# A hybrid decoder step: whole memory projections between window-attention units, one semaphore for the caches, one for the sinks, and an earlier first mask

**Trace summary.** One profiled execution on the slowest core, in us unless ns is written; L12 is line 12 of the kernel. 1 busy time (PEld: TensorE's weight loads), 2 busy tenths in 40 slices (PEclk: granted clock), 3 DMA queues, 4 the chain that ended last, 5 costly groups with the idle time before them and its releaser, 6 DMA issues. The chain is left out here.

```text
span 2199.0 us, 33910 instructions
## 1 busy us (share of the span) xinstructions
PE 2093.6 (95%) x12934; PEld 1894.5 (86%) x12934; DVE 1641.5 (75%) x3051; ACT 772.3 (35%) x1237; POOL 559.6 (25%) x354
## 2 busy tenths in 40 slices
PE   8999978979999899999999999999989999999998
PEld 7998868868865699999999999999977777878776
DVE  5636657657143522899999979999979888898898
ACT  4335431232241132232234444444433333333332
POOL 0000042000000000031211125555536555665530
PEclk9999979989999999999999999999999999999999
DMA  5223210051343040486775758888899999999993
GB/s 164 78 97 112 82 45 1 31 186 58 120 144 129 13 154 1 135 293 226 269 242 196 246 171 334 336 333 334 337 367 385 387 387 377 387 388 386 385 367 120
DMA packets 223216, 483.75 MB, mean 220 GB/s; under 512 B 12015, under 2 KB 137199, under 8 KB 221446
## 3 DMA queue, kind: packets, MB, share of 16 engines
q1 hardware_dynamic: 177030, 314.56, 40.3%
q0 software_dynamic: 46080, 167.79, 21.0%
HBM read 423.29 MB, written 58.36 MB: 219 GB/s over the span
## 5 line engine op out<-in xcount | busy, mean ns | idle before, releaser
L2879 PE MATMUL ps<-v_high_low,gated_high_low 128*128 128x512 f32 x2304 | 534.0, 393 | 24.2 <-ACT gated_high_low L2947 21.8
L2879 PEld LDWEIGHTS ps<-v_high_low,gated_high_low 128*128 128x128 f32 x2304 | 433.5, 189 | 124.5 <-ACT v_high_low L2945 26.0
L2483 PE MATMUL ps<-x_high_low,u_high_low 128*128 128x384 f32 x1024 | 355.6, 347 | 0.2 <-ACT u_high_low L2549 0.2
L2484 PE MATMUL ps<-x_high_low,u_high_low 128*128 128x384 f32 x1024 | 345.0, 337 | 0.0
L2600 POOL DMA_INDIRECT scores<-peer_u,kept x64 | 95.1, 1486 | 781.3 <-DVE kept L2720 604.7
L2971 POOL DMA_INDIRECT outputs<-peer_v,kept x138 | 247.1, 1790 | 179.5 <-DVE kept L2988 146.5
L2558 ACT ACTIVATE kept<-ps 128x384 f32<-128x384 f32 x128 | 62.9, 491 | 407.9 <-PE ps L2488 407.9
L2488 PE MATMUL ps<-x_high_low,u_high_low 128*128 128x384 f32 x1024 | 204.7, 341 | 0.0
L2483 PEld LDWEIGHTS ps<-x_high_low,u_high_low 128*128 128x128 f32 x1024 | 192.5, 188 | 0.5 <-ACT u_high_low L2549 0.5
L2484 PEld LDWEIGHTS ps<-x_high_low,u_high_low 128*128 128x128 f32 x1024 | 192.8, 188 | 0.0
L3051 DVE TENSOR_TENSOR v_high_low<-raw_v,v_high_low 128x1024 fp32r<-128x1024 f32 x120 | 146.1, 1218 | 52.4 <-ACT v_high_low L2945 52.4
(11 more groups left out here) (453 smaller groups left out, 4257.7 us busy)
## 6 DMA issues: line engine op xcount, KB each, us to landing
experts<-peer_u SPq DMA_DIRECT2D x63, 1024.0 KB, 7.4
raw_v<-peer_v SPq DMA_DIRECT2D x60, 1024.0 KB, 15.1
hidden<-kept SPq DMA_DIRECT2D x64, 384.0 KB, 4.4
gates<-scores SPq DMA_DIRECT2D x12, 2048.0 KB, 9.5
first_hidden<-hidden SPq DMA_DIRECT2D x16, 768.0 KB, 16.8
outputs<-gates SPq DMA_DIRECT2D x16, 768.0 KB, 13.4
outputs<-hidden SPq DMA_DIRECT2D x16, 768.0 KB, 15.8
first_gates<-gates SPq DMA_DIRECT2D x15, 768.0 KB, 14.2
```

The costliest lines, as they stand in the source:

```text
L2483: pe.matmul(o, utr[:, b, HI, k], xr[:, HI, k, 0:DN], start=(k == 0), stop=False)
L2484: pe.matmul(o, utr[:, b, HI, k], xr[:, LO, k, 0:DN], start=False, stop=False)
L2879: ins = pe.matmul(bank(c, 2 * t + h), gr[:, slot, x, DN * b + P * t:DN * b + P * t + P], vr[:, slot, y, D * b + 512 * h:D * b + 512 * h + ...
```

**Starting point.**

- median of 3 runs: 2201.09 us (2199.09 to 2201.19)
- the profiled execution: time / span: 2201.09 us / 2199.0 us
- busy share of the span: TensorE, VectorE, ScalarE, GpSimd: 95%, 75%, 35%, 25%
- window phase in the trace: about 175 to 281 us
- TensorE busy in 200 to 220, 220 to 240, 240 to 260 us: 20.00, 17.39, 20.00 us
- granted TensorE clock in the same stretches: 1.00, 0.98, 0.93

**Task.**

```python
# prompt: blocks of 128 queries see their own and the preceding 128 keys
s = jnp.einsum('bnqhgd,bnkhd->bnhgqk', qb, kb) * ATT_HEAD_DIM ** -0.5
p = sink_softmax(jnp.where(valid, s, NEG_INF), sinks)   # the learned sink joins max and sum
o = jnp.einsum('bnhgqk,bnkhd->bnqhgd', p, vb)
# sample: the same over 128 cached keys and values and the 4 new ones
kk = jnp.concatenate([past_k, k], 1); vv = jnp.concatenate([past_v, v], 1)
# memory keys and values, used by the cross attention of a later phase
mk = (mem @ w_ck).reshape(B, M, X_HEADS, X_HEAD_DIM)
mv = (mem @ w_cv).reshape(B, M, X_HEADS, X_HEAD_DIM)
```

**Patch.** The keys and values of the cache share one semaphore, and TensorE waits for all four transfers before it turns the cached keys. The five sink transfers share one semaphore, and the first mask waits for all five. VectorE's first mask moves ahead of the last two low parts of the memory, ScalarE's first exponentials move ahead of the sample's copies. Memory blocks 1, 2, 3 and 4 run whole after the values of units 0, 1, 3 and 5, and the weight splits of VectorE and ScalarE follow that plan.

```diff
--- before.py
+++ after.py
@@ -518,7 +518,7 @@
 
 
 
-BESIDE = range(1, 5)
+MEM_AFTER = {0: 1, 1: 2, 3: 3, 5: 4}
 
 
 def row_scales(c):
@@ -561,7 +561,7 @@
     params_in, nco_stored = c.sem("delta_params_in"), c.sem("new_conv_rows_stored")
     small_act, small_dve = c.sem("row_scales_by_act"), c.sem("row_scales_by_dve")
 
-    sink_in, sink_rows_in, keys_in, values_in = c.sem("sinks_in"), c.sem("sink_rows_in"), c.sem("window_cache_keys_in"), c.sem("window_cache_values_in")
+    sink_in, cache_in = c.sem("sinks_in"), c.sem("window_cache_in")
     turned, q_out, late_turned, late_out = c.sem("q_turned"), c.sem("q_turned_out"), c.sem("late_turned"), c.sem("late_turned_out")
     scored, masked, expd, ptd, pt_out, av_done, av_out = (
         c.sem(x) for x in ("scores_done", "scores_masked", "exp_done", "probs_turned", "probs_turned_out", "window_av_done",
@@ -574,16 +574,16 @@
     with nc.Block(no_gpsimd_drain=True) as block:
         @block.sync
         def _(sp):
-            for n in range(2):
-                sp.dma_start(kc[:, n], d.cache_swa_k[0, 4 * n:4 * n + 4].rearrange("b w h d -> w b (h d)")).then_inc(keys_in, 16)
-            sp.dma_start(sink, d.attn_sinks[0].partition_broadcast(P)).then_inc(sink_in, 16)
-            for n in range(2):
-                sp.dma_start(vc[:, n], d.cache_swa_v[0, 4 * n:4 * n + 4].rearrange("b w h d -> w b (h d)")).then_inc(values_in, 16)
+            for x, (to, of) in enumerate(((kc, d.cache_swa_k), (vc, d.cache_swa_v))):
+                for n in range(2):
+                    sp.dma_start(to[:, n], of[0, 4 * n:4 * n + 4].rearrange("b w h d -> w b (h d)")).then_inc(cache_in, 16)
+                if x == 0:
+                    sp.dma_start(sink, d.attn_sinks[0].partition_broadcast(P)).then_inc(sink_in, 16)
             sp.dma_start(alog, d.dn_a_log[0].partition_broadcast(P)).then_inc(params_in, 16)
             sp.dma_start(dtb, d.dn_dt_bias[0].partition_broadcast(P)).then_inc(params_in, 16)
             for j in range(4):
                 sp.dma_start(sink_rows[SAMP * j:SAMP * j + SAMP], d.attn_sinks[0, j:8:4].partition_broadcast(SAMP),
-                             allow_slow_non_contiguous=True).then_inc(sink_rows_in, 16)
+                             allow_slow_non_contiguous=True).then_inc(sink_in, 16)
             sp.dma_start(d.dn_conv_prompt[0, 0], nco[0:3]).then_inc(nco_stored, 16)
             sp.dma_start(d.dn_conv_sample[0].rearrange("b j c -> (b j) c"), nco[3:27]).then_inc(nco_stored, 16)
 
@@ -598,8 +598,7 @@
             for b in range(NB):
                 sp.dma_start(d.swa_k_sample[0].rearrange(flat)[b, P - NL:P], ha[NL * b:NL * b + NL, 4, 512:640]).then_inc(stored, 16)
                 sp.dma_start(d.swa_v_sample[0].rearrange(flat)[b, P - NL:P], ha[NL * b:NL * b + NL, 4, 640:768]).then_inc(stored, 16)
-            sp.wait_ge(keys_in, 32)
-            sp.wait_ge(values_in, 32)
+            sp.wait_ge(cache_in, 64)
             for to, of in ((d.swa_k_sample, kc), (d.swa_v_sample, vc)):
                 for n in range(2):
                     sp.dma_start(to[0, 4 * n:4 * n + 4, 0:P - NL].rearrange("b w h d -> w b (h d)"), of[NL:P, n]).then_inc(stored, 16)
@@ -616,18 +615,16 @@
 
         @block.tensor
         def _(pe):
-            def project_memory(i, rows=range(2)):
-                if 0 in rows:
-                    pe.wait_ge(w_lo, i + 1)
-                    if i:
-                        pe.wait_ge(mem_out, i)
-                    else:
-                        pe.wait_ge(mem_lo, 4)
-                for m in rows:
+            def project_memory(i):
+                pe.wait_ge(w_lo, i + 1)
+                if i:
+                    pe.wait_ge(mem_out, i)
+                else:
+                    pe.wait_ge(mem_lo, 4)
+                for m in range(2):
                     ins = passes3(pe, bank(c, 7)[:, XD * m:XD * m + XD], [[x[:, k, P * m:P * m + P] for x in (memh, meml)] for k in range(KD)],
                                   [[w_memh[i % 2][:, k], w_meml[i % M_RING][:, k]] for k in range(KD)])
-                if 1 in rows:
-                    ins.then_inc(mem_done, 1)
+                ins.then_inc(mem_done, 1)
 
             def turn_q(n, o):
                 for j in range(4):
@@ -699,7 +696,7 @@
             for j in range(5):
                 ins = pe.transpose(bank(c, 6)[:, SAMP * j:SAMP * j + SAMP], ha[0:SAMP, 4, P * j:P * j + P], ident[0:SAMP, 0:SAMP])
             ins.then_inc(late_turned, 1)
-            pe.wait_ge(keys_in, 32)
+            pe.wait_ge(cache_in, 64)
             pe.wait_ge(mem_lo, 4)
             pe.wait_ge(q_out, 4)
             for n in range(2):
@@ -713,8 +710,9 @@
                 turn_probs(u)
                 if u + 2 < nu:
                     scores(u + 2)
-                project_memory(BESIDE[u // 2], (u % 2,))
                 values(u)
+                if u in MEM_AFTER:
+                    project_memory(MEM_AFTER[u])
 
 
             pe.wait_ge(masked, nu)
@@ -739,8 +737,6 @@
                 pe.wait_ge(pt_out, nu + 1 + kv)
                 pk = pt[:, 2 * kv].rearrange("p (j q b l) -> p q b j l", q=2, b=NB, l=NL)
                 pn = pt[0:SAMP, 2 * kv + 1].rearrange("p (j q t) -> p q j t", q=2, t=SAMP)
-                if kv == 0:
-                    pe.wait_ge(values_in, 32)
                 for q in range(2):
                     new = bank(c, (6, 0)[kv])[HD * q:HD * q + HD, 0:2 * SAMP]
                     o = new.rearrange("p (j b l) -> p b j l", b=NB, l=NL)
@@ -788,19 +784,19 @@
             for i in range(4):
                 keep_turned_memory(i)
             split(1)
+            exps(0)
             act.wait_ge(late_turned, 1)
             act.copy(qt[:, 0:5, SEQ:TOK], bank(c, 6, 5 * SAMP).rearrange("p (j t) -> p j t", j=5)).then_inc(late_out, 1)
             for n in range(2):
                 act.wait_ge(late_turned, 2 + n)
                 act.copy(kct[:, n], bank(c, (7, 5)[n]).rearrange("p (b w) -> p b w", b=4)).then_inc(late_out, 1)
-            exps(0)
             for u in range(1, nu + 1):
                 if u < nu:
                     exps(u)
                 if u == 1:
                     keep_memory(0)
-                if u % 2 and u > 1:
-                    keep_memory(BESIDE[u // 2 - 1])
+                if u - 2 in MEM_AFTER:
+                    keep_memory(MEM_AFTER[u - 2])
                 keep_probs(u - 1)
                 if u == 1:
                     split(2)
@@ -809,10 +805,8 @@
                     act.activation(beta[:], hd[:, :, 0:4], ACT.Exp, scale=-1.0)
                     act.activation(alog, alog, ACT.Exp)
                     act.activation(dg[:], dg[:], ACT.Exp, scale=-1.0).then_inc(small_act, 1)
-                if u % 2 and u > 1:
-                    split(BESIDE[u // 2 - 1] + 2)
-            keep_memory(BESIDE[-1])
-            split(BESIDE[-1] + 2)
+                if u - 2 in MEM_AFTER:
+                    split(MEM_AFTER[u - 2] + 2)
             for kv in range(2):
                 act.wait_ge(masked_s, kv + 1)
                 act.activation(dsk[:, kv, 0:1], dsk[:, kv, 0:1], ACT.Exp)
@@ -892,13 +886,13 @@
             low_memory(0)
             low_memory(1)
             keep_q(1, 4, 3)
+            v.wait_ge(sink_in, 80)
+            mask(0)
             low_memory(2)
             low_memory(3)
             keep_q(2, 5, 4)
             keep_q(3, 4, 5)
             split(0)
-            v.wait_ge(sink_in, 16)
-            mask(0)
             mask(1)
             split(1)
             v.wait_ge(params_in, 32)
@@ -908,8 +902,10 @@
             for u in range(nu):
                 if u + 2 < nu:
                     mask(u + 2)
-                if u % 2 == 0:
-                    split(BESIDE[u // 2] + 1)
+                if u == 1:
+                    split(2)
+                if u - 2 in MEM_AFTER:
+                    split(MEM_AFTER[u - 2] + 2)
                 divide(u)
                 if 2 <= u < 2 + NT:
                     square(u - 2)
@@ -926,8 +922,6 @@
                                               over(cst(c, K_BM + 4 * SAMP * i, 4 * SAMP).rearrange("p (b t) -> p b t", b=4), 2, [P, 4, 4, SAMP]), ALU.mult)
                     ins.then_inc(qm_set, 1)
             v.tensor_scalar(ss[:], ss[:], RMS_EPS, None, ALU.add).then_inc(small_dve, 1)
-            split(BESIDE[-1] + 2)
-            v.wait_ge(sink_rows_in, 64)
             for kv in range(2):
                 v.wait_ge(scored, nu + 1 + kv)
                 v.wait_ge(ptd, nu)
```

**Outcome.** The edit cost 1.0% of the run time.

The changed kernel is slower: 2223.81 us (2219.65 to 2227.92 in 4 runs) against 2200.91 us of the kernel before, measured beside it (4 runs). The ratio is 1.0100 (1.0104 by the medians), with an interval of 1.0081 to 1.0119: 22.9 us more. In all, 15 executions of it were timed, with a mean of 2222.9 us; ten took 2219.2 to 2221.8 us and five 2227.4 to 2229.3. The profiled execution, 2228.68 us, is of the upper group, so its trace shows the loss near its largest, 28 us.

The account below looks back on a forecast made before the run. The prediction took TensorE to bound the window phase and summed waits alone: 5 + 5 + 10 - 7 = 13 us, about half a per cent. It gave 2213 us, 2206 to 2221, with a chance of 0.89 for slower.

Parts of the forecast that it names:

- TensorE bounds the phase, and a delay there reaches the end whole: Window phase, about 175 to 281 us, closed by a barrier on both sides: TensorE bounds it, its delays reach the end.
- the late start: Start of the window phase: the first mask waits for every sink transfer, so the first projection starts about 5 us later.
- The instructions stay the same, so the sum is made of waits alone.: Whole change: only the order and three semaphores change, so only waits were summed, 13 us in all.
- Projection 2 waits for its weight split: Loop: projection 2 waits for the mask of unit 3 (2.9 us) and a weight split (2.28 us), about 5 us.
- The values of units 3, 5, 6 and 7 wait: Loop: these units' value products wait for the mask, the exponentials and the copy, 10 us.
- Waits of before that go away: Window phase: of TensorE's earlier waits, 8.4 us in total at the largest, about 7 us go away.
- The other side, no loss because the waits are regained: Window phase: sinks land early, TensorE runs the loop without waits, time near 2200 us; chance 0.08 for the same.

**Why the prediction had the direction right and the size wrong.**

The main cause of the outcome has two parts. The new order opens waits of TensorE, about 13 us: with the waits in the loop filled by transposes that nothing reads, the changed kernel took 2213.67 us, 13.2 more than the kernel before (2200.51 us in 15 runs beside it), and TensorE's clock was at full from 196 to 288 us. The other 10 us (2223.81 against 2213.67; 9 by the mean of 15 executions) are TensorE at half its clock behind those waits. They lay on the path, since the kernel got faster although it did more work. The prediction gave 2213 us, 2206 to 2221: it held the first part only, and the time, 2223.81 us, came out above its range.

- **TensorE bounds the phase, and a delay there reaches the end whole.** This fits the change as made: in the profiled executions the window phase grew by 28.4 us, and all later phases together took 1917.2 us instead of 1918.0. It does not fit the start of the change alone, as the late start below shows.
- **"The instructions stay the same, so the sum is made of waits alone."** This step failed: the price of slower matmuls was put at nothing. The same 777 matmuls took 115.25 us instead of 99.25 in the phase, with a mean granted clock of 0.80 instead of 0.95. The trace of the kernel before had the warning. About its wait of 1.85 us ahead of the first projection the clock was 0.59 (184 to 188 us), and behind a wait of 2.56 us ahead of a later one it was 0.66 with TensorE busy throughout (240 to 244 us). The rows give start and end, length, busy time of TensorE, its weight loads, VectorE, ScalarE and GpSimd, and then the clock:

```profile
184.00:188.00 4.00, 2.80 (x13) 2.83 (x14) 3.86 (x10) 2.49 (x9) 0.00 (x0) 0.59 0.91 302
240.00:244.00 4.00, 4.00 (x26) 4.00 (x25) 2.36 (x2) 1.53 (x1) 0.00 (x0) 0.66 0.95 298
```

A wait should have been priced with the slow matmuls behind it. The Trainium skill, TensorE: Matmul & The Clock Gate, Part 1, says that "the default state is throttled, and activity releases the throttle"; the changed kernel's trace agrees, at 0.50 to 0.58 about the waits in its loop where the clock is 1.00 with these waits filled.

- **The late start, 5 us.** The mechanism was right: the first mask waited 5.57 us for the sinks, and the first projection started at 191.59 instead of 185.20 us. TensorE's waits up to there grew by 5.4 us (6.55 + 0.55 + 0.97 against 0.79 + 1.85). What reaches the end is less sure: with the start of the change alone put into the kernel before, it took 2202.05 us, 1.5 more, 0.7 to 4.8 by the interval, though its window phase was 5.5 us longer in the profiled execution.
- **Projection 2 waits for its weight split, 5 us.** Right in cause, 4.27 us in size. With VectorE's third split moved back ahead of the division of unit 0 this wait was gone and the time fell by 7.0 us at the median; its four executions, 2209 to 2222 us, lie too far apart to show that the wait cost more than its length.
- **The values of units 3, 5, 6 and 7 wait, 10 us.** The four waits are there, but they measure 1.58, 1.52, 1.16 and 1.16 us, 5.4 in all. The term was nearly twice too large. Its ground was loose too: it named units 2, 4, 6 and 7 as those without a projection between turning their probabilities and using them, while in the changed program no unit has one there.
- **Waits of before that go away, 7 us.** Wrong: the 8.4 us behind this term were idle time of the weight loads, which overlap the matmuls. The matmuls of the kernel before waited only once in the loop, 2.56 us ahead of one projection:

```profile
238.91 0.36 PE L196 MATMUL ps<-mem_weight_high,mem_high 128*128 128x256 f32 x1 [2.56 <-ACT layer L770]
```

The two wrong terms cancelled by luck: the loop's waits grew by 4.27 + 5.4 - 2.56 = 7.1 us, where 5 + 10 - 7 = 8 was forecast, and TensorE's idle time in the phase grew by 12.4 us where the sum was 13.

- **The other side, no loss because the waits are regained.** The whole change regained nothing: the loss was larger than the waits. For the start alone most of the phase's 5.5 us did not reach the end, but the loop was not what gave them back: its one wait stayed at 2.41 us against 2.56.

One thing stays open. The start alone cost 1.5 us and the block order alone 12.8, together they cost 22.9 (20 in the faster of the changed kernel's two groups of executions). The loop of the kernel with the block order alone has five waits of the same lengths as the changed kernel's. Yet in the changed kernel's trace the clock was at half from 268 to 284 us, and with the block order alone it was 1.00 in the corresponding stretch. An estimate puts that stretch at about 7 us, if all its matmuls go as the value products that took 3.68 and 3.95 us in it and 2.00 and 2.16 with the waits filled. So it is a likely part of the difference, but why the clock fell in one case and not in the other was not tested.

**What to carry to other kernels.**

Price a wait of TensorE by its length and by the matmuls behind it: here 13 us of waits cost 20 us in the faster group of executions and 28 in the slower, 23 at the median. Cut up long matmul blocks that depend on nothing near them, and put the pieces where the engine would otherwise wait for another. In the kernel before, the half projections stood between the turning of the probabilities and their use, and TensorE waited for none of ScalarE's copies of them; with whole projections elsewhere it waited for four, 5.4 us in all. When judging idle time, take the rows of the matmuls, not of the weight loads, whose waits overlap them.

**What the runs showed of the hardware.**

A wait of only 1.5 us was followed by a fall to half clock: after the waits of 1.58 and 1.52 us the changed kernel's granted clock was 0.51 at 236 to 240 and 0.50 at 256 to 260 us. But the length of the wait alone does not decide. With VectorE's third split moved back, a wait of 1.57 us in the place of the 1.58 left the clock at 1.00 from 224 to 236 us. Two waits of 1.16 us in the same place were followed by 0.50 until 284 us in the changed kernel and by 1.00 in two others, with the block order alone and with the third split moved back. The mean clock of the changed kernel's executions goes with their time: 0.971 to 0.975 near 2220 us, and 0.968 to 0.969 near 2228 us, while the kernel with the waits filled had 0.978 to 0.979 in every execution and kept within 3 us. The Trainium skill, TensorE: Matmul & The Clock Gate, Part 1, says that the number of slow matmuls varies from run to run of one kernel; the two groups agree with that.
